# Normed row and half of the VectorE sums in PSUM, a ring of 13 gathered rows, sums on TensorE freed by pairs, and new numbers of gathers per stage

### Which function is being tuned?

```python
q = (xb @ w_q).reshape(PEER_BLOCK, PEER_HEADS, 2, PEER_HALF)
s = jnp.einsum('thjd,hjkd->thjk', q, sub_keys)
...
u = expert_u[eidx]               # 128 rows of 1024 per token
v = expert_v[eidx]               # 128 rows of 1024 per token
act = gelu(einsum('td,thkd->thk', xb, u))      # xb = rmsnorm(h, ln_ffn)
return einsum('thk,thkd->td', g * act, v)
...
out = rmsnorm(h, ln_final)
```

### What does the change do?

The normed row that the dot products read (`u2`) is built in PSUM banks 6 and 7, seen as one tile `wide` of 128x1024: TensorE spreads the gain over the partitions by eight small products, and VectorE multiplies in place. The odd half of the VectorE sums (`acc`) and the squares of the norm go to the same tile; the gain of the norm behind the experts is spread on TensorE as well. The unused branch `BESIDE` goes. The rows `u2`, `acc` and `rowb` in SBUF and the loads of the two gains fall away, and the ring has 13 rows instead of 10. A sum on TensorE takes four gathered rows; it now signals, and is waited for, two rows at a time. The table `QUOTA` and the two factors `CX` and `CY` are set anew. For tiles 0 and 3 the weights are no longer transposed.

```diff
--- before.py
+++ after.py
@@ -18,12 +18,13 @@
...
 NW = 3
-NR = 10
+NR = 13
...
@@ -34,13 +35,12 @@
...
 VPE = (1, 2)
-BESIDE = ()
 VW = 1.5
...
 PLACES = ("early", "beside", "ring")
-CX = 2.8
-CY = 1.4
-QUOTA = {('mixer', 1, 1): 19, ('mixer', 1, 2): 23, ('late', 1): 6, ('sum', 1): 22, ('mixer', 2, 0): 98, ('mixer', 2, 1): 66, ('mixer', 2, 2): 47, ('late', 2): 8, ('sum', 2): 86, ('query', 2): 66, ('top', 3): 29, ('attend', 0): 136, ('heads', 0): 76, ('wout', 0): 40, ('attend', 2): 36, ('heads', 2): 13, ('wout', 2): 4, ('feed', 0): 26, ('feed', 0, 0): 24, ('feed', 0, 1): 30, ('feed', 0, 2): 47, ('feed', 0, 3): 12, ('down', 0, 0): 27, ('down', 0, 1): 128, ('top', 1): 2, ('top', 2): 32, ('top', 0): 2, ('mixer', 1, 0): 0}
+CX = 2.0
+CY = 1.7
+QUOTA = {('mixer', 1, 1): 17, ('mixer', 1, 2): 25, ('late', 1): 4, ('sum', 1): 22, ('mixer', 2, 0): 92, ('mixer', 2, 1): 66, ('mixer', 2, 2): 47, ('late', 2): 14, ('sum', 2): 86, ('query', 2): 84, ('top', 3): 31, ('attend', 0): 114, ('heads', 0): 90, ('wout', 0): 42, ('attend', 2): 36, ('heads', 2): 9, ('wout', 2): 8, ('feed', 0): 14, ('feed', 0, 0): 50, ('feed', 0, 1): 20, ('feed', 0, 2): 33, ('feed', 0, 3): 22, ('down', 0, 0): 25, ('down', 0, 1): 148, ('top', 1): 0, ('top', 2): 32, ('top', 0): 0, ('mixer', 1, 0): 0}
 
@@ -444,44 +444,39 @@
...
 
-    def dot(t, k):
-        if k == 0:
-            pl.add("urow", t, v=vc(1024))
-        pl.add("dot", t, k, v=1.3)
-        if k == 127:
-            pl.hold(("wturn", t), 6, ("act", "wturn", t))
-            pl.add("wturn", t)
-    def four(t, k):
-        if t in VPE:
-            if k == 0:
-                for half in range(2):
-                    pl.hold(("rows", t, half), 6 + half, ("dve", "h2e", t, half))
-            pl.add("rows", t, k)
-        else:
-            for i in range(4 * k, 4 * k + 4):
-                pl.add("vrow", t, i, v=1.3)
-        if k == 31:
-            pl.add("h3", t, v=4 * vc(1024))
-    ahead = 0
+    def both(key, t, emptied):
+        for half in range(2):
+            pl.hold((key, t, half), 6 + half, emptied)
     for t in range(NT):
-        if ahead <= t:
-            yield ("chosen", t)
-            for k in range(128):
-                dot(t, k)
-                yield 1
-        ahead = t + 1
-        if t in BESIDE:
-            yield ("chosen", t + 1)
-            ahead = t + 2
+        yield ("chosen", t)
+        both("urow", t, ("dve", "dot", t, 127))
+        pl.add("urow", t, v=vc(1024))
+        for k in range(128):
+            pl.add("dot", t, k, v=1.3)
+            if k == 127:
+                if t in VPE:
+                    pl.hold(("wturn", t), 6, ("act", "wturn", t))
+                pl.add("wturn", t)
+            yield 1
+        both("sums", t, ("dve", "h2e", t))
         for k in range(32):
-            four(t, k)
-            yield 4
-            if t in BESIDE:
+            if t in VPE:
+                for pair in range(2):
+                    pl.add("rows", t, k, pair)
+                    if (k, pair) != (31, 1):
+                        yield 2
+            else:
                 for i in range(4 * k, 4 * k + 4):
-                    dot(t + 1, i)
-                    yield 1
+                    pl.add("vrow", t, i, v=1.3)
+                if k < 31:
+                    yield 4
+        both("squares", t, ("act", "squares", ("h3", t)))
+        for half in range(2):
+            pl.take(("gain", t, half), "lo", ("dve", "h3", t, half))
+        pl.add("h3", t, v=4 * vc(1024))
+        yield 2 if t in VPE else 4
 
@@ -574,7 +569,6 @@
...
         wpl = sb("wpl", [128, 512])
-        rowb = sb("rowb", [128, 1024])
         wr = [sb(f"wr{i}", [128, WSLOT]) for i in range(NW)]
@@ -586,18 +580,18 @@
...
         wr += [rows[:, 2304 * i:2304 * i + 2304] for i in range(3)]
-        u2 = sb("u2", [128, 1024])
         eidxT = sb("eidxT", [128, NT, 128], U32)
...
         wz = [sb(f"wz{i}", [128, 16 * 32 + 32]) for i in range(2)]
-        acc = sb("acc", [128, 1024])
         dots = sb("dots", [128, 128])
...
         aneg = sb("aneg", [128, 32])
-        bank = [ctx.enter_context(nc.psum_tensor(f"ps{i}", [128, 512], F32)) for i in range(8)]
+        bank = [ctx.enter_context(nc.psum_tensor(f"ps{i}", [128, 512], F32)) for i in range(6)]
+        wide = ctx.enter_context(nc.psum_tensor("ps67", [128, 1024], F32))
+        bank += [wide[:, 0:512], wide[:, 512:1024]]
         xm = ring[NR - 1][0:16, :]
@@ -773,7 +767,7 @@
...
             elif u[0] == "rows":
-                jobs += [("row", u[1], u[2], c) for c in range(4)]
+                jobs += [("row", u[1], u[2], 2 * u[3] + c) for c in range(2)]
         job_of = {u: i for i, u in enumerate(jobs)}
@@ -817,7 +809,7 @@
...
                     old = jobs[i - NR]
-                    w.wait_ge(*(pe.at("rows", *old[1:3]) if old[0] == "row" else dve.at(*old)))
+                    w.wait_ge(*(pe.at("rows", *old[1:3], old[3] // 2) if old[0] == "row" else dve.at(*old)))
                 e.indirect_dma_start(ring[i % NR], None, A[table],
@@ -829,7 +821,7 @@
...
                     else:
-                        ahead = job_of[("row", u[1], u[2], 3) if u[0] == "rows" else u] + 1 + NR
+                        ahead = job_of[("row", u[1], u[2], 2 * u[3] + 1) if u[0] == "rows" else u] + 1 + NR
                     while issued < min(len(jobs), ahead) and jobs[issued][1] in chosen:
@@ -1055,26 +1047,45 @@
...
 
-                elif kind == "wturn":
+                elif kind == "urow":
+                    t = u[1]
+                    for half in range(2):
+                        ps("urow", t, half)
+                    for k in range(8):
+                        x = mm(wide[:, 128 * k:128 * k + 128], W["lnffn"][:, k:k + 1].to_broadcast([128, 128]), ident,
+                               k % 4 == 0, True)
+                    x.then_inc(*pe.up(*u))
+                elif kind == "wturn" and u[1] in VPE:
                     t = u[1]
...
                 elif kind == "rows":
-                    _, t, k = u
+                    _, t, k, pair = u
                     w.wait_ge(*act.at("wz", t, k // 4))
-                    for c in range(4):
+                    for c in (2 * pair, 2 * pair + 1):
                         i = job_of["row", t, k, c]
...
                     for half in range(2):
-                        b = ps("rows", t, half) if k == 0 else bank[6 + half]
-                        for c in range(4):
+                        b = ps("sums", t, half) if k == 0 else bank[6 + half]
+                        for c in (2 * pair, 2 * pair + 1):
                             i = job_of["row", t, k, c]
...
                     x.then_inc(*pe.up(*u))
+                elif kind == "h3":
+                    t = u[1]
+                    for half in range(2):
+                        b = ps("gain", t, half)
+                        for k in range(4):
+                            j = 4 * half + k
+                            x = mm(b[:, 128 * k:128 * k + 128], W["lnfin"][:, j:j + 1].to_broadcast([128, 128]), ident,
+                                   k == 0, True)
+                        x.then_inc(*pe.up("gain", t, half))
 
@@ -1548,37 +1559,36 @@
...
                     t = u[1]
-                    b = bank[pl.bank["wturn", t][0]]
                     w.wait_ge(*dve.at("dot", t, 127))
-                    if t:
-                        w.wait_ge(*pe.at("wturn", t - 1))
-                        if t - 1 not in VPE:
-                            w.wait_ge(*dve.at("vrow", t - 1, 127))
-                    else:
-                        w.wait_ge(*dve.at("wzset"))
-                    if t + 1 < NT:
-                        e.dma_start(u2[:], A["lnffn"]).then_inc(rowa_in, 16)
+                    before = max((x for x in VPE if x < t), default=None)
+                    if t and t - 1 not in VPE:
+                        w.wait_ge(*dve.at("vrow", t - 1, 127))
+                    if before is not None:
+                        w.wait_ge(*pe.at("wturn", before))
                     e.activation(wgt[:], dots[:], ACT.Gelu).then_inc(*act.up("gelu", t))
-                    w.wait_ge(*pe.at("wturn", t))
-                    e.activation(wT[:], b[:, 0:128], ACT.Copy).then_inc(*act.up("wturn", t))
+                    if t in VPE:
+                        w.wait_ge(*pe.at("wturn", t))
+                        e.activation(wT[:], bank[pl.bank["wturn", t][0]][:, 0:128], ACT.Copy
+                                     ).then_inc(*act.up("wturn", t))
 
                 elif kind == "rows":
-                    _, t, k = u
-                    if k % 4 == 0:
+                    _, t, k, pair = u
+                    if k % 4 == 0 and pair == 0:
                         r = k // 4
                         for z in ((0, 1) if r == 0 else (r + 1,) if r < 7 else ()):
+                            w.wait_ge(*dve.at("wzset"))
                             w.wait_ge(*act.at("wturn", t))
...
                             if z > 1 or before is not None:
```

(43 more changed lines are left out.)

### What does the profiler show before the change?

How to read it: one execution, slowest core, us unless ns; L and a number is a source line. 1 busy time by engine, 2 the same in 40 slices (tenths; PEclk the granted TensorE clock), 3 DMA queues, 4 the chain that set the end, 5 groups by cost and what they waited for, 6 DMA issues and landing times.

```text
span 2762.9 us, 32223 instructions
## 1 busy us (share of the span) xinstructions
PE 2182.4 (79%) x12080; PEld 1723.3 (62%) x12080; DVE 1547.2 (56%) x3605; ACT 706.2 (26%) x2076; POOL 1203.6 (44%) x1060
## 2 busy tenths in 40 slices
PE   7998787978737999799795452377667999996798
PEld 6998687978636888688662042233366555446585
DVE  2441176863699999966438379710076777671200
ACT  5662234731314555500110110011113000001310
POOL 0000003442465555676456667766564766530000
PEclk8999888989868999999897676688777999998899
DMA  5655557999697999899899889999987999983266
GB/s 224 225 210 199 215 200 268 411 374 383 226 379 268 398 399 360 306 392 416 306 407 353 329 323 363 379 348 354 368 350 258 372 414 415 414 317 137 92 229 243
DMA packets 186811, 871.90 MB, mean 316 GB/s; under 512 B 20880, under 2 KB 21136, under 8 KB 154400
## 3 DMA queue, kind: packets, MB, share of 16 engines
q0 software_dynamic: 147456, 536.94, 50.9%
q1 hardware_dynamic: 38192, 329.25, 30.6%
q10 hardware_dynamic: 1008, 3.67, 0.4%
HBM read 867.68 MB, written 2.10 MB: 315 GB/s over the span
## 4 chain that ended last, share of the span: by engine, by line
PE 53%; DVE 16%; DMA 12%; POOL 7%; issue 6%; ACT 5%; another core or an unknown queue 0%; DVEq 0%; ACTq 0%; SPq 0%
PE ps L848 52%; POOL rows L821 7%; DMA rows<-in_pu,eidx 6%; DVE rows L2067 5%; DMA rows<-in_pv,eidxT 4%; DVE acc L2087 1%; DVE h L2087 1%; DMA wr<-in_wso 1%; DVE tmpx L1711 1%; ACT L1230 1%; ACT L1228 1%; ACT junk L1254 1%; DVE xc L1711 0%; POOL oh L842 0%; DMA out<-rows 0%
## 5 line engine op out<-in xcount | busy, mean ns | idle before, releaser
L821 POOL DMA_INDIRECT rows<-in_pu,eidx x512 | 638.2, 1246 | 487.0 <-DVE dots L2067 331.2
L2067 DVE CUSTOM_DVE_ANT_0 rows<-rows,u 128x1024 f32<-128x1024 f32 x512 | 609.4, 1222 | 116.2 <-DMA rows<-in_pu,eidx 106.6
L848 PE MATMUL ps<-uT,wr 128*128 128x128 f32 (+2 forms) x3456 | 555.9, 320 | 7.5 <-ACT ynT L1416 3.7
L848 PEld LDWEIGHTS ps<-uT,wr 128*128 128x128 f32 x3456 | 507.3, 197 | 40.5 <-issue 8.5
L848 PE MATMUL ps<-hT,wr 128*128 128x128 f32 (+2 forms) x1984 | 407.3, 369 | 9.5 <-ACT hT L1269 7.0
L848 PEld LDWEIGHTS ps<-hT,wr 128*128 128x128 f32 x1984 | 304.0, 198 | 111.9 <-issue 10.3
L821 POOL DMA_INDIRECT rows<-in_pv,eidx x256 | 284.5, 1111 | 196.2 <-DVE h L2087 98.3
L821 POOL DMA_INDIRECT rows<-in_pv,eidxT x256 | 250.0, 976 | 166.3 <-PE ps L848 81.7
L848 PE MATMUL ps<-rows,wz 128*32 128x512 f32 x1024 | 165.1, 774 | 109.0 <-DMA rows<-in_pv,eidxT 100.5
L842 POOL TENSOR_TENSOR over<-over 128x256 f32<-128x256 f32 x8 | 9.1, 1167 | 408.6 <-DVE over L1875 408.6
L2087 DVE SCALAR_TENSOR_TENSOR acc<-rows,wgt,acc 128x1024 f32<-128x1024 f32 x126 | 162.4, 1289 | 19.4 <-DMA rows<-in_pv,eidx 11.8
(11 more groups left out here) (391 smaller groups left out, 2739.4 us busy)
## 6 DMA issues: line engine op xcount, KB each, us to landing
wr<-in_wg SPq DMA_DIRECT2D x48, 1536.0 KB
wr<-in_wgu SPq DMA_DIRECT2D x44, 1024.0 KB
wr<-in_wsc SPq DMA_DIRECT2D x24, 1536.0 KB
wr<-in_wso SPq DMA_DIRECT2D x24, 1536.0 KB
wr<-in_wgate SPq DMA_DIRECT2D x24, 1024.0 KB
wr<-in_wqku SPq DMA_DIRECT2D x18, 1024.0 KB
wr<-in_wdn SPq DMA_DIRECT2D x12, 1536.0 KB
wr<-in_wo SPq DMA_DIRECT2D x12, 1024.0 KB
```

The source lines that it names most:

```text
L821: e.indirect_dma_start(ring[i % NR], None, A[table], bass.IndirectOffsetOnAxis(ap=index[:, t, k:k + 1], axis=0)).then_inc(gathered[i % NR] ...
L848: return e.matmul(o, l, r, start=start, stop=stop, skip_group_check=True)
L2067: e.tensor_tensor_reduce(row, row, u2[:], 1.0, 0.0, MUL, ADD, dots[:, k:k + 1]).then_inc(*dve.up(*u))
```

### How long did it take before?

| | before |
|---|---|
| median time | 2768.18 us |
| profiled execution, its time | 2764.73 us |
| its span | 2762.9 us |
| PE busy | 2182.4 us (79%) |
| VectorE busy | 1547.2 us (56%) |
| GpSimd busy | 1203.6 us (44%) |
| granted clock of TensorE, mean | 0.882 |
| moved by DMA | 871.90 MB, mean 316 GB/s |
| dot product, `rows<-rows,u` | 512 times, 1222 ns each |
| gather issue on GpSimd | 1024 times, 976 to 1246 ns each |

### What did the forecast say?

Gathers of expert rows were taken to set the pace from 1320 to 2000 us, with bandwidth not used up. The sum was 2768 - 28 (ring) - 15 (new numbers) + 7 (small products) = 2732 us, range 2690 to 2785.

### What happened to the run time?

Slower: a run takes 1.9% more time than it did.

The changed kernel takes 2820.63 us (median of 8 runs, 2813.76 to 2823.41) against 2767.23 us beside it: ratio 1.0192, 95% interval 1.017 to 1.0214. It is 53 us slower; the forecast was 2732 us, in a range of 2690 to 2785 us.

What follows compares the result with a forecast made beforehand.

Steps and rivals of the forecast that it cites:

- PSUM as an operand costs VectorE nothing: VectorE reading an input from PSUM: no added cost, from 421 ns against 425 ns at the same shape; no term in the sum.
- 28 us from a longer ring: Stretches from 1440 to 2000 us: three more ring rows let three more gathers be under way, -28 us.
- a ceiling of 83 us: Transfers from 1440 to 2000 us: 199 MB at 417 GB/s would take 477 us instead of 560.
- Rows given back in twos: TensorE sums of gathered rows: PE frees ring rows by twos, counted with the longer ring, no cost of its own.
- 15 us from the new numbers: Gathers ahead of the two attention stages: new numbers save 29 us of standstill, a third or more stays won, -15 us.
- 7 us for small products: TensorE: 16 small products per token tile for two gains, and a wait for squares before each normed row, +7 us.
- the other side: Banks 6 and 7 used in turn: TensorE stands twice for 13.4 us, ring gains nothing, 2795 us; slower 0.13.

### Why was the prediction wrong?

**The main cause.** The changed kernel is 1.92% slower, 2820.6 against 2767.2 us, because the dot products read the normed row in PSUM. With that move alone (and one wait that guards it) in the kernel before, the ratio is 1.0192; with everything but that move, and a ring of 12 rows, it is 0.9978. The operand acts through GpSimd: with one input of the dot in PSUM the gather issue falls from 1.99 to 0.94 us while VectorE streams dots, and gathers follow each other every 1.24 us for long stretches. In one such stretch TensorE started one instruction every 1.4 us in the middle of a product, and in another ScalarE began on finished work 20 us late. TensorE's unexplained waits, in which the profile shows nothing that it waited for, rise from 42.5 to about 129 us. With the row in PSUM as before but a GpSimd instruction of 0.31 us behind each gather for a dot (one gather every 1.46 us), they are 15.7 us and the kernel takes 2748.1 us, ratio 0.9946. So it is the fast issue, and not the reading of PSUM, that costs the time.

The unexplained waits are a sign of the loss and not its sum. With the row alone moved they grow by 87 us, but other waits shrink (that for `up`, which VectorE writes, from 107.6 to 28.6 us), and all of TensorE's idle time grows by only 14 us of the span's 56. The other 42 us are busy time for the same 12,080 matmuls, 2182.4 against 2224.0 us, and 2189.3 us with the gathers spaced. The mean granted clock was 0.882, 0.872 and 0.878 in the three; how much of the 42 us the clock makes and how much the late instructions was not separated. Nor is a fast issue the only source of such waits: with the new numbers of gathers alone in the kernel before they are 87.9 us at an issue as slow as before.

**"PSUM as an operand costs VectorE nothing."** For VectorE this is right, 1216 ns a dot against 1222 ns. The step that failed is what the sum made of it: the move to PSUM got no term of its own, because only the engine that reads the operand was asked. The page of before gave 1246 ns for an issue beside the dots, 1111 ns beside the VectorE sums and 976 ns beside the TensorE sums, a sign that VectorE's work slows GpSimd. What GpSimd would do when let go, and what that would hit, was put at nothing without a reason; by the ratio of that move alone it costs 53 us.

The Trainium skill says in "SBUF — State Buffer", section "Who interferes with whom", that a VectorE instruction with two SBUF inputs contends with GpSimd instructions that read SBUF, and that one with at most one SBUF input, outside VectorE's two-port modes, does not contend. The traces agree with the second half, 0.94 us an issue; for the first they show that issuing a gather, whose row numbers lie in SBUF, is slowed too, 1.99 us. The page also holds that TensorE and ScalarE never wait for others at SBUF; the delays seen here, instructions that start late, are another matter and don't test that.

**28 us from a longer ring.** Three more ring rows were to win back a third of a ceiling of 83 us. Not found: with 10 rows instead of 13 the changed kernel has the ratio 1.0176 against 1.0192, within the noise. VectorE's waits for gathered rows did fall, from 106.6 us to nothing that the profile lists, but the kernel before with only the row in PSUM, whose ring has 10 rows, has only 6.5 us of them, so there it was the issue and not the ring. With the slow issue the parts may still be worth something: the new numbers alone give 1.0166, and together with a ring of 12, sums by pairs and the gains in PSUM 0.9978, while TensorE's wait for the rows of its sums falls from 99.5 to 27.5 us; which of these parts does it wasn't separated. The ceiling was worked out from the rate of transfer alone, as if GpSimd and TensorE would simply follow.

**Rows given back in twos.** Taken for a gain without a price. A unit of two rows occupies TensorE 1.91 us, as one of four did (1.92 us), because four rows run beside each other in the time of two. TensorE's time for these sums rose from 165 to 215 us, and with the sums taken by fours again the changed kernel took 2800.5 us, ratio 1.0152: about 11 us of the loss, at the edge of the noise.

**15 us from the new numbers.** The prediction counted 18 gathers fewer issued at a standstill. In the changed kernel the new numbers are worth 0.27% (1.0192 against 1.0219 with the old ones, intervals overlapping), 7 us that noise could make. In the kernel before they cost 1.66%; why was not followed up. The count itself is off. By the sums of the tables, the old one puts 506 gathers ahead of the first attention stage and not 504, and the plan catches up to 512 there (`due = max(due, given)`), so that 764 and not 756 lie ahead of the second: 6 and 4 are missing. The new table leaves 2 missing at the second. That makes 8 gathers fewer, an estimate of 13 us at 1.6 us each instead of 29.

**7 us for small products, and the other side.** The risk named was TensorE standing at the turns of banks 6 and 7, two stands of 13.4 us. All of these turns are still in the kernel with the row back in SBUF, which is not slower than before, so they aren't the cause. The 2795 us given for that case are 2768 and the two stands; with the prediction's own -15 and +7 they would be 2787. That the time could end on the slower side was given 0.13, and the reason given was the wrong one.

**What stays open.** What it is that unbroken gathers hold up, the issuing engine's writes or the transfers themselves, so that TensorE starts an instruction only every 1.4 us, wasn't tried; the spaced kernels change both at once. Nor was the changed kernel run with its gathers spaced, with sums by pairs or by fours.

### What carries over to other kernels?

When an operand moves to another memory, look at the engines that work beside its reader as well as at the reader: here the mean time of GpSimd's issues by kind of work beside them (1246, 1111 and 976 ns) showed it before the change. A faster issuer isn't always better: when waits for data shrink and waits that the profile puts down to nothing grow, space the issues a little and look again. Too much spacing brings the waits for data back (0.9946 with a gather every 1.46 us, 1.002 with one every 1.65 us). Before sums that run beside each other in four column groups are split for a finer release, count the time of one unit, which here stayed the same with half the work.

### What did the runs show of the hardware?

- The issue of a 512 KB gather took 0.94 us beside VectorE dots with one input in PSUM and 1.99 us beside dots with both in SBUF; the means over 512 issues were 947 and 1246 ns.
- A VectorE dot of 128x1024 in fp32 took 1216 ns with one input in PSUM and 1222 ns with both in SBUF.
- With gathers every 1.24 us TensorE in one stretch started an instruction every 1.4 us for 10 us, and ScalarE in another began copies 20 us after the transposes that they read; with gathers every 1.46 us the unexplained waits fell from 129.6 to 15.7 us.
- fp32 matmuls of 512 columns on groups of 32 columns of the array took as long for four groups as for two: 16 in 1.92 us, 8 in 1.91 us.
